# Splitting the first value slots of a forgetting attention in another order around the norm

### Which function is being tuned?

```python
def second_block(x, c, ...):
    c_act = jax.nn.silu(c)
    for l in range(DEPTH_2):                 # 2
        sh1, sc1, g1, sh2, sc2, g2 = jnp.split(c_act @ w_ada[l] + b_ada[l], N_MOD, axis=-1)
        h = modulate(x, sh1, sc1)
        if l < N_A:                          # layer 0
            y = short_conv_mixer(h, conv_w_in[l], conv_w[l], conv_w_out[l])
        else:                                # layer 1
            if l == N_A:
                k, v, log_fcum = shared_kv(x, c, w_ada_kv, b_ada_kv, w_k, w_v, w_f, b_f)
            y = forgetting_attention(h, attn_w_q[j], k, v, log_fcum, attn_w_o[j])
        x = layer_norm(DEEPNORM_ALPHA * x + g1[:, None, :] * y, ln1_g[l], ln1_b[l])
        h = modulate(x, sh2, sc2)
        y = swiglu(h, ffn_w_gate[l], ffn_w_up[l], ffn_w_down[l])
        x = layer_norm(DEEPNORM_ALPHA * x + g2[:, None, :] * y, ln2_g[l], ln2_b[l])
```

### Which lines change?

The order of instructions is changed in five places; no instruction of the computation is added or removed but that fv3 is now copied and split in two halves instead of whole. At the entry to the forgetting attention the second half of fv0's low part stands ahead of the norm's sums, ScalarE copies fv2 after it has handed in `take`, fv1's second half and the first sums of block 1 stand within `take`, and the two `fold`s stand in turn 9 of the feed-forward before. In every feed-forward gate slot 2 is copied and split after turn 1's gate sum, one modulation step goes from turn 0 to turn 2, and gate slot 10 is split ahead of a modulation step. In the mixer ScalarE copies the probabilities before it waits for the gated linear attention, and w_out768 is split before the low part of the weighed values.

```diff
@@ -320,7 +320,7 @@
         return self.ps[:, bank, at:at + P]
 
 
-SEAM_SLOTS = ("up0.0", "gate0.1", "v0", "b0", "up1.0", "gate1.1", "fv0", "fv1", "fv2", "up2.0", "gate2.1")
+SEAM_SLOTS = ("up0.0", "gate0.1", "v0", "b0", "up1.0", "gate1.1", "fv0", "fv1", "fv2", "fv3", "up2.0", "gate2.1")
 LAST_SLOTS = ("w_out768", "down0.10", "conv_out3", "down1.10", "fo3", "down2.10")
 TAKE_TO = {MIX: "a", FFN0: "a", CONV: "a", FFN1: "a", FOXKV: "a", FOXQ: "b", FFN2: "b"}
 TURN_OF = {MIX: 0, FFN0: 1, CONV: 2, FFN1: 3, FOXKV: 4, FOXQ: 4, FFN2: 5}
@@ -922,13 +922,20 @@
         act.wait_ge(sig("x_added"), added)
         square(c.scr[tb][:, 512:D], c.x_res[:, tb, 512:D], c.stats[:, 10 + tb:11 + tb]).then_inc(sig("squares"), 1)
 
-    def ln_squares(stage, tb):
+    def ln_square0(stage, tb):
 
         t0, t1, nm0, nm, apart, less, sq0, sq1, r, shift = c.norm_pieces(tb)
         act.wait_ge(sig("ln_mean"), 2 * stage + tb + 1)
         square(c.side_out(tb, 0), c.scr[tb][:, 0:512], sq0, bias=nm0)
+
+    def ln_square1(stage, tb):
+        t0, t1, nm0, nm, apart, less, sq0, sq1, r, shift = c.norm_pieces(tb)
         act.wait_ge(sig("ln_added"), 2 * stage + tb + 1)
         square(c.side_out(tb, 1), c.scr[tb][:, 512:D], sq1, bias=nm0).then_inc(sig("squares"), 1)
+
+    def ln_squares(stage, tb):
+        ln_square0(stage, tb)
+        ln_square1(stage, tb)
 
     def feed_forward(n):
 
@@ -959,9 +966,9 @@
         high(at[f"down{n}.0"])
         silu(0)
         up_low(0)
-        high(at[f"gate{n}.2"])
         hidden_high(0)
         gate_low(1)
+        high(at[f"gate{n}.2"])
         silu(1)
         up_low(1)
         hidden_high(1)
@@ -1081,9 +1088,9 @@
     copy_out("mv0", c.mv[:, :, 0:COLS])
     high(at["mv1"])
     copy_out("mq1", c.mq[:, 2:4, :], DH ** -0.5)
+    copy_probs(c.probs_t, 0)
     act.wait_ge(sig("gla_y"), 1)
     split_high(c.xs_b, 2, c.oo)
-    copy_probs(c.probs_t, 0)
     weighed_high(c.xs_b, 4, 0)
     high(at["w_out0"])
     copy_out("mk1", c.mk[:, 2:4, :])
@@ -1141,12 +1148,14 @@
     ln_squares(1, 0)
     high_side("fv1", 0)
     high_side("fv1", 1)
-    high_side("fv2", 0)
     act.wait_ge(sig("folded"), 3)
     take(FOXKV, 0)
+    high_side("fv2", 0)
     high_side("fv2", 1)
-    ln_squares(1, 1)
-    high(at["fv3"])
+    ln_square0(1, 1)
+    high_side("fv3", 0)
+    ln_square1(1, 1)
+    high_side("fv3", 1)
     take(FOXKV, 1)
     act.activation(c.pick[:, :], c.pick_ones, ACT.Copy).then_inc(sig("pick_ok"), 1)
     zeros = act.activation(c.minus_f[:, :].rearrange("p (a n) -> p a n", a=3), c.ident[:, None, :].to_broadcast([P, 3, P]), ACT.Copy, scale=0.0)
@@ -1490,12 +1499,11 @@
         gate_sum(0)
         low(at[f"down{n}.0"])
         up_sum(0)
-        low(at[f"gate{n}.2"])
         hidden(0)
         hidden_low(0)
-        next_ada()
         gate_sum(1)
         next_ada()
+        low(at[f"gate{n}.2"])
         up_sum(1)
         hidden(1)
         next_ada()
@@ -1503,6 +1511,8 @@
         for turn_ in range(2, TURNS - 2):
             low(at[f"up{n}.{turn_}"])
             low(at[f"down{n}.{turn_ - 1}"])
+            if turn_ == 2:
+                next_ada()
             gate_sum(turn_)
             next_ada()
             low(at[f"gate{n}.{turn_ + 1}"])
@@ -1515,12 +1525,16 @@
         turn_ = TURNS - 2
         low(at[f"up{n}.{turn_}"])
         gate_sum(turn_)
+        low(at[f"gate{n}.{turn_ + 1}"])
         next_ada()
-        low(at[f"gate{n}.{turn_ + 1}"])
         low(at[f"up{n}.{turn_ + 1}"])
         up_sum(turn_)
         hidden(turn_)
         hidden_low(turn_)
+        if n == 1:
+            dve.wait_ge(sig("mods"), 10)
+            fold(0, "ln2", 0, 7)
+            fold(1, "ln2", 0, 9)
         turn_ = TURNS - 1
         low(at[f"down{n}.{turn_ - 2}"])
         gate_sum(turn_)
@@ -1652,8 +1666,8 @@
     ada_step(2)
     divide(c.probs, c.soft, 1)
     low(at["w_out512"])
+    low(at["w_out768"])
     weighed_low(c.xs_b, 6, "moba1")
-    low(at["w_out768"])
     low(at["gate0.0"])
     dve.wait_ge(sig("row2_landed"), 16)
     add_rms(0, 0, 3, c.row_gain[2])
@@ -1721,21 +1735,23 @@
     low_side("gate1.1", 1)
     feed_forward(1)
 
+    low_side("fv0", 1)
     ln_sum(1, 0, 4, "down1.10")
-    dve.wait_ge(sig("mods"), 10)
-    fold(0, "ln2", 0, 7)
-    fold(1, "ln2", 0, 9)
     ln_scale(1, 0, 11)
-    low_side("fv0", 1)
     low_side("fv1", 0)
     dve.wait_ge(sig("folded"), 3)
-    take(FOXKV, 0, lambda: ln_first(1, 1, "down1.10"))
-    low_side("fv1", 1)
-    ln_second(1, 1, 4, "down1.10")
+
+    def while_high_parts():
+        low_side("fv1", 1)
+        ln_first(1, 1, "down1.10")
+
+    take(FOXKV, 0, while_high_parts)
     low_side("fv2", 0)
     low_side("fv2", 1)
+    ln_second(1, 1, 4, "down1.10")
+    low_side("fv3", 0)
     ln_scale(1, 1, 12)
-    low(at["fv3"])
+    low_side("fv3", 1)
     take(FOXKV, 1)
     dve.wait_ge(sig("w_used"), at["down1.10"] + 1)
     take(FOXQ, 0)
```

### What does the profiler show before the change?

One profiled execution on the slowest core, in us unless ns is written; L12 is line 12 of the kernel. 1 busy time (PEld: TensorE's weight loads), 2 busy tenths in 40 slices (PEclk: granted clock), 3 DMA queues, 4 the chain that ended last, 5 costly groups with the idle time before them and its releaser, 6 DMA issues.

```text
span 938.2 us, 12996 instructions
## 1 busy us (share of the span) xinstructions
PE 898.0 (96%) x5152; PEld 771.7 (82%) x5152; DVE 745.9 (80%) x1054; ACT 492.9 (53%) x680; POOL 77.7 (8%) x154
## 2 busy tenths in 40 slices
PE   5999989999999999989999999899999899999996
PEld 4898778888888898878888888678877788888885
DVE  5688758889787799988989887689888888675566
ACT  5786555445445554455445445466465554454451
POOL 5000020000010100011000010020000101000001
PEclk9999999999999999999999999999999999999999
DMA  5565729988885497538888885156653786556421
GB/s 212 195 250 189 271 107 371 349 297 323 318 311 204 157 383 270 216 142 343 319 322 321 332 310 206 67 202 217 205 207 142 297 334 242 191 192 239 180 90 46
DMA packets 33548, 224.44 MB, mean 239 GB/s; under 512 B 4224, under 2 KB 4752, under 8 KB 7504
## 3 DMA queue, kind: packets, MB, share of 16 engines
q1 hardware_dynamic: 22208, 155.33, 44.1%
q0 software_dynamic: 10960, 67.92, 20.1%
q10 hardware_dynamic: 320, 0.37, 0.1%
HBM read 222.54 MB, written 1.06 MB: 238 GB/s over the span
## 4 chain that ended last, share of the span: by engine, by line
PE 70%; DVE 15%; ACT 6%; issue 5%; DMA 2%; POOL 1%; SPq 0%; DVEq 0%; ACTq 0%; POOLq 0%
PE ps L396 24%; PE ps L426 20%; PE ps L395 10%; DVE lo L1250 3%; PE ps L463 3%; DVE landing L1327 2%; DMA landing<-in_weights 2%; PE ps L443 2%; ACT hi L814 2%; PE ps L412 2%; PE ps L507 2%; PE ps L398 1%; DVE work L1303 1%; PE ps L523 1%; DVE lo L1259 1%
## 5 line engine op out<-in xcount | busy, mean ns | idle before, releaser
L1250 DVE TENSOR_TENSOR lo<-landing,hi 128x2048 fp32r<-128x2048 f32 x135 | 306.3, 2285 | 38.5 <-ACT hi L814 38.4
L396 PE MATMUL ps<-xs_a,hi 128*128 128x512 f32 x816 | 282.4, 396 | 1.4 <-DVE lo L1250 1.4
L814 ACT ACTIVATE hi<-landing 128x2048 fp32r<-128x2048 f32 x135 | 254.8, 1907 | 19.3 <-DMA landing<-in_weights 19.3
L395 PE MATMUL ps<-xs_a,lo 128*128 128x256 f32 x714 | 199.1, 279 | 0.0
L396 PEld LDWEIGHTS ps<-xs_a,hi 128*128 128x128 f32 x816 | 147.5, 188 | 30.7 <-issue 2.5
L395 PEld LDWEIGHTS ps<-xs_a,lo 128*128 128x128 f32 x714 | 134.6, 189 | 4.6
L1327 DVE SCALAR_TENSOR_TENSOR landing<-landing,work 128x1024 f32<-128x1024 f32 x112 | 132.3, 1219 | 5.2 <-DMA landing<-in_ada 5.2
L396 PE MATMUL ps<-xs_b,hi 128*128 128x512 f32 x368 | 127.6, 396 | 0.0
L426 PE MATMUL ps<-hi,xs_b 128*128 128x512 f32 x416 | 116.2, 390 | 1.3 <-DVE work L1471 1.3
L426 PEld LDWEIGHTS ps<-hi,xs_b 128*128 128x128 f32 x416 | 77.7, 188 | 17.8 <-DVE work L1471 1.9
L395 PE MATMUL ps<-xs_b,lo 128*128 128x256 f32 x322 | 89.8, 279 | 0.0
(11 more groups left out here) (279 smaller groups left out, 1314.5 us busy)
## 6 DMA issues: line engine op xcount, KB each, us to landing
landing<-in_weights SPq DMA_DIRECT2D x146, 1024.0 KB, 6.0
landing<-in_ada POOLq DMA_DIRECT2D x56, 1024.0 KB, 5.4
work<-gate_rows POOLq DMA_DIRECT2D x4, 512.0 KB, 4.2
work<-in_ln_g POOLq DMA_DIRECT2D x4, 512.0 KB, 4.9
work<-in_ln_b POOLq DMA_DIRECT2D x4, 512.0 KB, 7.1
x_res<-in_x SPq DMA_DIRECT2D x2, 512.0 KB, 4.8
work<-in_moba_bias POOLq DMA_DIRECT2D x1, 1024.0 KB, 9.9
out<-x_res SPq DMA_DIRECT2D x4, 256.0 KB, 2.1
```

Source lines behind the costliest of these rows:

```text
L395: pe.matmul(out[:, 0:S], lo[:, h, w], xs[:, k, 0, :], start=False, stop=False)
L396: last = pe.matmul(out, hi[:, h, w], xs[:, k, :, :].rearrange("p a n -> p (a n)"), start=(k == 0), stop=(k == KB - 1))
L814: act.activation(c.hi[:, n % NHL, :], c.raw[:, place, :], ACT.Copy).then_inc(sig("w_hi"), 1)
L1250: dve.tensor_tensor(c.lo[:, h, :], c.raw[:, place, :], c.hi[:, h, :].bitcast(F32), ALU.subtract).then_inc(sig("w_lo"), 1)
```

### How fast was the old version?

| what | value |
|---|---|
| median of the runs | 940.22 us |
| the profiled execution's own time, its span | 939.45 us, 938.2 us |
| TensorE busy | 898.0 us (96%) |
| VectorE busy | 745.9 us (80%) |
| ScalarE busy | 492.9 us (53%) |
| one whole `low` (L1250), one half (L1259) | 2285 ns, 1219 ns |
| one product L1327 of a modulation step, two to a step | 1219 ns |
| last product before the wait at the attention's entry ends | 603.93 us |

### What was expected?

TensorE was taken to set the end, busy for 898 of 938 us, so only its gaps could be won. 5 + 1.5 + 1 = 7.5 us, less 1 us for later waits, gave 6.5 us: 933.7 us, between 930.0 and 937.0.

### What happened to the run time?

Change in run time: -0.85%.

The changed kernel takes 932.73 us (median of 4 runs, 929.37 to 933.61) against 940.23 us for the kernel before: the ratio is 0.9915, 95% interval 0.9898 to 0.9931, 7.5 us by the medians. The profiled execution took 929.37 us, the fastest of the four; its mean granted clock was 0.998, that of the other three 0.993 to 0.994.

What follows compares the result with a forecast made beforehand.

Steps and rivals of the forecast that it cites:

- the entry: Entry to forgetting attention: fv3's first half ends near 619 instead of 623.9 us, 5 us gained of the 8 possible.
- the first turns: Feed-forwards: gate_sum of turn 1 comes earlier; 2.0 us of waits over three, 1.5 us in the sum.
- the mixer together with gate slot 10: Last low half of a gate slot and w_out768's come earlier; waits of 1.4 and 1.5 us, 1 us counted in all.
- The 1 us taken off for later waits: No place given: 1 us deducted from the 7.5 us sum for what returns as later waits.
- The wait at the entry: Entry to forgetting attention: fv2 lands near 599, no longer ahead of the activations; TensorE's 4.3 us wait for them goes.
- The clock behind the wait: Entry to forgetting attention: granted clock 0.84; 20 us pass from 603.9 to near 623.9 where about 12 us are needed.
- only TensorE's gaps can be won: Whole kernel: TensorE sets the end and is busy for 898 of 938 us, so only its gaps can be won.
- The new wait before the second transposes: Entry: second block's norm comes near 615, three halves end near 612.5; some 2.6 us of new waiting.
- The feared loss from the modulation step moved to turn 2: Feed-forwards: 2.4 us of VectorE work before gate_sum; 7 us if all lost, 943 us with seam at 4; slower 0.03.
- Gate slot 10 split ahead of the modulation step: Feed-forwards: a gate slot's last low half comes earlier; part of 1 us counted together with w_out768's.
- The mixer: w_out768's low half comes earlier; part of 1 us counted together with a gate slot's last low half.

### Why was the prediction right, and where it was not?

The main cause of the measured 7.5 us is the entry to the forgetting attention. With that part of the change alone the kernel took 935.65 us, 4.7 us less than before; with all but that part, 937.3 us, 3.1 us less. The forecast was 933.7 us, in a range of 930.0 to 937.0; measured were 932.7 us.

The total came closer than its terms. By the starts of TensorE's products in the profiled execution the entry gives 5.9 us up to the first product of fv3 (forecast 5), the first turns 2.5 us (1.5), and the mixer together with gate slot 10 0.2 us (1), which is 2.1 us gained in the mixer and 1.9 us lost at gate slot 10. The 1 us taken off for later waits had no place of its own; in its stead the clock falls behind two new waits in the slower executions. That these errors cancel to 1 us is luck; the main mechanism is not.

**The wait at the entry (forecast: the 4.3 us go).** Right. ScalarE had the copy of a value slot ahead of the activations in its queue, and the slot's fetch began only after a low half that VectorE made behind the norm. The kernel before, ScalarE first and then TensorE:

```profile
605.71 1.06 ACT L822 ACTIVATE hi<-landing 128x1024 fp32r<-128x1024 f32 x1 [6.00 <-DMA landing<-in_weights]
606.67 0.79 ACT L841 ACTIVATE half<-ps,folded 128x128 f32<-128x128 f32 x2
```

```profile
608.28 1.22 PE L426 MATMUL ps<-hi,xs_a 128*128 128x512 f32 x2 [4.34 <-DVE xs_a L1283]
```

With only that low half moved ahead of the norm the kernel took 933.9 us; with only the copy moved behind the activations, 935.4 us. Either takes away the wait, and the two medians are not apart beyond their uncertainty.

**The clock behind the wait (forecast as part of 20 us that shrink to 15).** Right in kind, and a little small: the stretch shrank by 5.9 us. Behind the 4.3 us wait the granted clock was 0.75 and then 0.57 in two windows of 5 us:

```profile
605.00:610.00 5.00, 1.72 (x4) 1.44 (x5) 2.13 (x6) 4.29 (x10) 0.00 (x0) 0.75 0.00 2
610.00:615.00 5.00, 5.00 (x14) 3.88 (x14) 4.86 (x11) 1.84 (x5) 0.83 (x1) 0.57 0.43 128
```

In every traced execution without that wait the stretch from the first value product to the transposes ran at the full 2.4 GHz. Up to the last product before the transposes it was 3.0 us shorter. Where late low halves were waited for instead, it was 1.0 us shorter (a wait of 1.4 us, with the early low half alone) or 0.4 us (waits of 0.7 and 1.4 us, with the copy behind the activations alone). So by the starts of the products the 5.9 us are 4.5 us at the wait, 3.0 us of clock and 0.5 us at a wait for fv3 that is gone, less 2.1 us for the new wait. The forecast began with the words that only TensorE's gaps can be won; these 3.0 us came out of its busy time. The trace agrees with the page "TensorE: Matmul & The Clock Gate" of the Trainium skill, section "What's actually happening", which has the array at 1.2 GHz after idling and at 2.4 GHz when busy.

**The new wait before the second transposes (forecast: some 2.6 us).** Right in kind, 1.93 us measured. What was not foreseen is that the clock falls behind it in some executions and not in others: the same wait of 1.95 us was followed by 1.00 in one profile of the changed kernel and by 0.66 in another. The fall behind this wait cost some 1.5 us, one behind a wait of 1.95 us at the end of a feed-forward 1.3 us. The same section of the Trainium skill says that the number of slow matmuls at the start of one kernel varied between its runs; no run here shows that, but the two profiles differ in the same way in the middle of one. The wait itself comes from VectorE, which now makes both low halves of fv2 ahead of the second block's part of the norm: with only the early low half moved, and that order left alone, the transposes were not waited for, and a wait of 1.40 us for a low half stood before the third half slot instead.

**The first turn of the feed-forwards (forecast 2.0 us of waits gone, counted 1.5).** Right, and counted too small: at the product behind each gate sum the changed kernel gains 1.15, 0.43 and 0.88 us, 2.5 us together. The feared loss from the modulation step moved to turn 2 did not come: no product from there to turn 9 starts later by it; the lead stays at 5.0 us from 176 to 290 us.

**Gate slot 10 split ahead of the modulation step (forecast: part of 1 us gained).** This step failed, in its sign. TensorE does come to the slot 0.6 and 1.2 us earlier in the first two feed-forwards, but at the last half slot it loses 1.5 and 2.1 us, because there VectorE's queue sets the time. With the new order VectorE stands 1.11 us until ScalarE has made the slot's high part, and then has the modulation step still to do; its last low half comes that much later. With this one move undone the kernel took 930.2 us, beside 932.6 us for the changed kernel on the same chip. The intervals of these two overlap; what shows the loss is the traces, in which the stretch from the mixer's end to the last half slots of the second feed-forward is 1.9 us shorter with the move undone. The argument had looked at a wait of TensorE and not at what VectorE had left to do until the end of the stage. The 1 us that was taken off for "later waits" happened to lie near this loss; no such wait had been worked out.

**The mixer (forecast: part of the same 1 us).** Too small. The slot split earlier gave 0.9 us, and copying the probabilities before the wait for the gated linear attention took away a wait of 1.1 us, worth 1.2 us, that the forecast had left out. No run changed the mixer alone; this is read from the traces. These 2.1 us and the 1.9 us lost at gate slot 10 nearly cancel, so the two together gave 0.2 us where 1 us was counted.

### What carries over to other kernels?

When an engine's queue holds a copy that waits for a transfer, with something urgent behind it, look at what starts the transfer: here one half-slot subtraction moved ahead of a norm (933.9 us) was worth no less than the whole reordering of this entry (935.65 us). A wait of the engine that sets the end is worth removing only if the engine that feeds the end of the stage does not come later by it: moving a subtraction ahead of free work made that free work due later. And a stall left over of 2 us may cost 1.3 to 1.5 us more in clock in one execution and nothing in the next, so one profile is not enough to price it.

### What was not expected of the hardware?

A tiny GpSimd instruction took far longer beside some of VectorE's work. The addition on one column in the norm (L1903 before, L1919 after) took, from the timelines of GpSimd, the kernel before first:

```profile
597.57 0.38 POOL L1903 TENSOR_SCALAR norm_cols<-norm_cols 128x1 f32<-128x1 f32 x1 [40.01 <-ACT ps L904]
...
614.17 2.25 POOL L1903 TENSOR_SCALAR norm_cols<-norm_cols 128x1 f32<-128x1 f32 x1 [15.57 <-ACT ps L904]
```

```profile
594.82 0.38 POOL L1919 TENSOR_SCALAR norm_cols<-norm_cols 128x1 f32<-128x1 f32 x1 [41.67 <-ACT ps L904]
...
607.95 1.19 POOL L1919 TENSOR_SCALAR norm_cols<-norm_cols 128x1 f32<-128x1 f32 x1 [12.10 <-ACT ps L904]
```

It took 0.38 us while VectorE worked on pieces of eight columns (597.57 us) and also while VectorE did nothing (594.82 us), 2.25 us while VectorE ran two half slots (613.90 to 616.25 us), and 1.19 us beside one (607.67 to 608.89 us). In the two long cases it ends 0.17 and 0.25 us after VectorE's subtraction. The page "SBUF — State Buffer" of the Trainium skill, section "SBUF: two separate sides", says that VectorE with two inputs from SBUF and a reading GpSimd instruction shut each other out of a shared port for a whole instruction. The span beside one half slot agrees; beside two the instruction was held for both, and what happened between them the rows do not show. No run took only the subtraction away, so it is not shown as the cause. But the norm, and with it the 1.93 us wait, stands behind that instruction in the chain, and the half slot beside it is the first half of fv3, which the change put there. An estimate from these rows: without the 0.8 us between 1.19 and 0.38 us that wait would be some 1.1 us.
